# One layer of a hybrid decoder on eight cores: four score tiles, and a pair's exponentials one half-step later

## The chip, the cores and the metric

The kernel runs on the 8 cores of one Trainium2 chip, the same program on each with its own share of the tokens. The time is device microseconds of the slowest core. A core has five engines that the text names as the profile does: PE (matrix products), DVE, ACT and POOL (elementwise work) and SP (which here only issues DMAs). Each runs its own list of instructions strictly in order, and the engines meet through semaphores.

## The reference

Two groups of tokens (new prompts, and a decode sample) go through one layer: RMSNorm, one input projection that is split into q, k, v, a conformer input u (a GLU) and two sigmoid gates, banded attention with a sink beside a depthwise convolution, a gated mix, an output projection, and an MLP with squared ReLU. The part that this document is about is the attention:

```python
def _sink_attention(q, k, v, mask, sink):
    s = jnp.einsum('nqkgd,nskd->nkgqs', q, k) * ATTN_SCALE
    s = jnp.where(mask, s, NEG)
    sk = sink.reshape(1, N_KV_HEADS, GROUP, 1, 1)
    m = jnp.maximum(jnp.max(s, axis=-1, keepdims=True), sk)
    e = jnp.exp(s - m)
    den = jnp.sum(e, axis=-1, keepdims=True) + jnp.exp(sk - m)   # sink column absorbs mass
    p = (e / den).astype(v.dtype)
    return jnp.einsum('nkgqs,nskd->nqkgd', p, v)
```

A query block of 128 tokens reads its own and the previous key block, under a mask that leaves each query 128 keys. There are 16 query heads on 4 key heads of 64 channels.

## The kernel before, in words

A core has 2112 tokens, worked through as three blocks (`GROUPS`) of 5, 6 and 5 attention blocks; the first block also has a halo, the last one 64 sample tokens. A block goes through all its stages before the next starts. All dense products are made of groups of 16 matmuls into one of the PSUM banks; the result of a group is taken out of PSUM by ACT or DVE.

Everything is recorded by a small layer (`Prog`): `do(engine, ...)` appends an instruction to that engine's list and works out which semaphores it has to wait for from the names that it reads and writes. So the order of the Python calls is the order on each engine, and all instructions have the line of the recorder, L130.

The attention of a block is a side task. `run(main, side, per)` draws one dense group at a time from a main stage and after it, by a credit of about 0.8 to 1.03 a group, one half-step of `att_stage`. The main stages are the second q stage, `ub_stage(0)`, `ua_stage(1)` and `ub_stage(1)`, eight dense groups each. How their groups leave PSUM differs: in the q stage by one DVE instruction, in `ua_stage` by one ACT copy, and in both `ub_stage`s by ACT into a `ring` tile (a tanh) and then by DVE, which multiplies `ring` with the `GT` tile (`glu`). While attention runs, dense groups have four banks (ps0 to ps3), scores have two (ps4, ps5: one for each of the two key heads of a pair), transposes ps6 and the attention output ps7.

A unit (`Pair`) is one query block with two key heads of four query heads each. Its steps:

- A: the scores against its own key block into ps4 and ps5, and two ACT copies of them into the score tiles `Sp` (names sp, in TMP); the sink column (`nsk`) is put into each tile by POOL (names sk).
- B: the scores against the previous key block into the same two banks; for each key head DVE takes those that the mask selects into the score tile (COPY_PREDICATED) and forms the minimum (TENSOR_REDUCE; the scores are negated); then ACT makes four exponentials for each key head, each with its row sum, from TMP into AT (names P).
- N: DVE takes the reciprocals of the sums, POOL multiplies P by them.
- Tr: PE transposes the eight P tiles into ps6, DVE multiplies them with the two masks into PT (`AT<-ps,msk`, two instructions).
- V: PE multiplies PT with v into ps7, and ACT or DVE in turn copy that out.

The sample tokens of the last block have units of their own (`SPair`), with one exponential for each half. The half-steps of unit k are recorded in `att_stage`'s last loop in this order: V of unit k-3, A of k, N of k-1, end of the half-step; Tr of k-2, B of k, end of the half-step. There are two score tiles, one for each key head, and six P tiles in a ring of three units.

Of the kernel before, what the change touches and what calls it, by code (L numbers as in the profile page):

```python
# [154 lines left out]
def build():  # L155
    nc = bass.Bass("TRN2", target_bir_lowering=False)
    es = ExitStack()
    with es:
# [45 lines left out]
        AT = sb("AT", [128, 5168], BF16)  # L204
# [15 lines left out]
        sm = sb("sm", [128, 3, 6, 4], F32)  # L220
        ps = [es.enter_context(nc.psum_tensor(f"ps{i}", [128, 512], F32)) for i in range(8)]

        P = Prog(nc, es)
# [6 lines left out]
        gtf = GT[:, :]  # L230
        gtb = GT[:, :].bitcast(BF16)
        tf = TMP[:, :]
        Pb = [AT[:, i * 520:(i + 1) * 520].rearrange("p (g c) -> p g c", g=4) for i in range(6)]
        PT = [AT[:, 3120 + i * 1024:3120 + (i + 1) * 1024] for i in range(2)]
        atf = AT[:, :].bitcast(F32)

        seq = {}
# [271 lines left out]
        def kv_stage(G):  # L509
            ko, ks_ = G.lay["k"]  # L510
            vo, vs_ = G.lay["v"]
            nv = G.nb + 1 + (1 if G.SA else 0)
            place("R2", [("kT", ko, ko + 2 * ks_)] + [(f"v{i}", vo + i * vs_, vo + (i + 1) * vs_) for i in range(nv)])
            kst = tf[:, 1040:1424].rearrange("p (a c) -> p a c", c=192)
            vst = tf[:, 1424:1680]
            vst2 = tf[:, 1680:1936]
            s = load_slab()
            if G.SA:
                place("TMP", [("tail", 4160, 7744)])
                place("MIX", [("KcT", 0, 8192), ("vcb", 8192, 16384), ("vs8", 16384, 20480), ("qc", 20480, 21504)])  # L520
                dmas("pool", [(mxb[:, 0:4096].rearrange("p (a b w) -> p a b w", a=2, b=16), kcf[:, :, :, :])], writes=["KcT"],
                     sem="d_kc")
                dmas("pool", [(mxb[:, 4096:8192].rearrange("p (b c) -> p b c", c=256), cv.rearrange("b w c -> w b c"))],
                     writes=["vcb"], sem="d_vc")
            lo = 0 if G.HL else 128
            if not G.HL:
                do("act", "copy", ["ckT"], ["kT"], out=G.kT[:, :, 0:128], in_=ckT[:, :, :])
                do("act", "copy", ["cvt"], ["v0"], out=G.vt[:, 0, :], in_=cvt[:, :])
            cs = [(0, G.T // 2), (G.T // 2, G.T // 2)]
            tiles = list(G.tiles)  # L530
            for c0, n in cs:
                for m in range(2):
                    b = dense(s, m, n, lambda kc: G.nT[:, kc, c0:c0 + n], lambda kc: nk_(G, kc, c0, n))
                    do("act", "activation", [f"ps{b}"], ["kT"], out=G.kT[:, m, lo + c0:lo + c0 + n], in_=ps[b][:, 0:n], func=AF.Copy)
                    if G.SA and c0 + n == G.T:
                        do("act", "activation", [f"ps{b}"], ["tail"], out=kst[:, m, :], in_=ps[b][:, n - 192:n], func=AF.Copy)
                    yield
                while tiles and tiles[0][0] + tiles[0][1] <= c0 + n:
                    t0, w, src = tiles.pop(0)
                    b = bank("d")  # L540
                    vi = t0 // 128 + (0 if G.HL else 1)
                    for kc in range(16):
                        do("pe", "matmul", [f"w{s}"] + nk_(G, kc, t0, w), [f"ps{b}"], inc=(kc == 15), out=ps[b][0:w, 0:256],
                           lhsT=G.nT[:, kc, t0:t0 + w], rhs=wsl[s][:, kc, 256:512], start=(kc == 0), stop=(kc == 15))
                    do("dve", "tensor_copy", [f"ps{b}"], [f"v{vi}"], out=G.vt[0:w, vi, :], in_=ps[b][0:w, 0:256])
                    if G.SA and vi >= G.nb:
                        do("dve", "tensor_copy", [f"ps{b}"], ["tail"], out=(vst if w == 128 else vst2)[0:w, :], in_=ps[b][0:w, 0:256])
                    yield
            if G.SA:
                dmas("sp", [(k_o[:, :, :], kst), (v_o[:, :], vst), (vs_o[:, :], vst2[0:64, :])], reads=["tail"], sem="d_o3")  # L550
            if not G.last:
                do("act", "copy", ["kT"], ["ckT"], out=ckT[:, :, :], in_=G.kT[:, :, G.TP:G.TP + 128])
                do("act", "copy", [f"v{G.nb}"], ["cvt"], out=cvt[:, :], in_=G.vt[:, G.nb, :])
# [131 lines left out]
                    yield  # L685

        def att_stage(G):
            place("AT", [(f"P{i}_{g}", i * 1040, (i + 1) * 1040) for i in range(6) for g in range(4)]
                  + [(f"PT{i}", 6240 + i * 2048, 6240 + (i + 1) * 2048) for i in range(2)])
            place("TMP", [(f"{k}{i}", i * 2064, (i + 1) * 2064) for i in range(2) for k in ("sp", "sk")])  # L690
            Sp = [tf[:, i * 516:(i + 1) * 516].rearrange("p (g c) -> p g c", c=129) for i in range(2)]
            Sps = [tf[:, i * 516:i * 516 + 265] for i in range(2)]
# [32 lines left out]
            class Pair:  # L725
                def __init__(self, k, i, a):
                    self.k, self.i, self.a = k, i, a
                    self.s3 = [(k % 3) * 2 + j for j in range(2)]

                def scores(self, blk):  # L730
                    i, a = self.i, self.a
# [7 lines left out]

                def A(self):  # L740
                    self.scores(1)
                    for j in range(2):
                        b = rings["S"][j]
                        do("act", "activation", [f"ps{b}"], [f"sp{j}"], out=Sp[j][:, :, 0:128],
                           in_=ps[b][:, :].rearrange("p (g c) -> p g c", g=4), func=AF.Copy)
                    for j in range(2):
                        kv = 2 * self.a + j
                        do("pool", "tensor_copy", ["cst"], [f"sk{j}"], out=Sp[j][:, :, 128], in_=nsk[:, kv * 4:kv * 4 + 4])

                def B(self):  # L750
                    self.scores(0)
                    for j in range(2):
                        b, s3, sp = rings["S"][j], self.s3[j], Sp[j][:, :, 0:128]
                        do("dve", "copy_predicated", [f"ps{b}", "msk", f"sp{j}"], [f"sp{j}"], out=sp, mask=mpv,
                           data=ps[b][:, :].rearrange("p (g c) -> p g c", g=4))
                        if G.g == 0 and self.i == 0:
                            do("dve", "tensor_tensor", ["msk", f"sp{j}"], [f"sp{j}"], out=sp, in0=sp, in1=mad, op=ALU.add)
                        do("dve", "tensor_reduce", [f"sp{j}", f"sk{j}"], [f"nm{s3}"], out=sm[:, 0, s3, :], in_=Sp[j], axis=AX.X, op=ALU.min)
                        for g in range(4):
                            do("act", "activation", [f"sp{j}", f"sk{j}", f"nm{s3}"], [f"P{s3}_{g}", f"dn{s3}"], out=Pb[s3][:, g, 0:129],  # L760
                               in_=Sp[j][:, g, :], func=AF.Exp, scale=-1.0, bias=sm[:, 0, s3, g:g + 1],
                               accum_out=sm[:, 1, s3, g:g + 1])

                def N(self):
# [29 lines left out]

            class SUnit:
                def __init__(self, k, j, p):
                    self.p, self.s2, self.s3 = p, j, (k % 3) * 2 + j

                def S(self):
                    p, s2, s3 = self.p, self.s2, self.s3  # L800
                    rk = ["qc", "kT", "KcT"]
                    for hh in range(2):
                        b = rings["S"][hh]
                        hs = slice(hh * 64, hh * 64 + 64)
                        for a in range(2):
# [6 lines left out]
                        do("dve", "tensor_tensor", [f"ps{b}", "msk"], [f"sp{s2}"], out=Sps[s2][hs, 0:264], in0=ps[b][hs, 0:264],  # L812
                           in1=smk[hs, :], op=ALU.add)
                    do("dve", "tensor_copy", ["cst"], [f"sk{s2}"], out=Sps[s2][:, 264:265], in_=nsk[:, 16:17])
                    do("dve", "tensor_reduce", [f"sp{s2}", f"sk{s2}"], [f"nm{s3}"], out=sm[:, 0, s3, 0:1], in_=Sps[s2], axis=AX.X, op=ALU.min)
                    do("act", "activation", [f"sp{s2}", f"sk{s2}", f"nm{s3}"], [f"P{s3}_{g}" for g in range(4)] + [f"dn{s3}"],
                       out=Pb[s3][:, :, :].rearrange("p a b -> p (a b)")[:, 0:265], in_=Sps[s2], func=AF.Exp, scale=-1.0,
                       bias=sm[:, 0, s3, 0:1], accum_out=sm[:, 1, s3, 0:1])

                def N(self):  # L820
# [42 lines left out]
            class SPair:  # L863
# [6 lines left out]
                def B(self):  # L870
                    self.u[1].S()

                def N(self):
                    for u in self.u:
                        u.N()
# [20 lines left out]
            for k in range(n + 3):  # L896
# [381 lines left out]
```

How the kernel before makes its waits and increments, by code:

```python
            def run(engobj, name):  # L124
                for waits, fn, inc in self.streams[name]:
                    for s, v in waits:
                        engobj.wait_ge(self.semh[s], v)
                    if fn is None:
                        continue
                    ins = getattr(engobj, fn[0])(*fn[1], **fn[2])
                    if inc is not None:
                        ins.then_inc(self.semh[inc[0]], inc[1])
```

## Time and profile before

| | us |
|---|---|
| median of 3 runs | 3495.3 |
| lowest run | 3494.09 |
| the profiled execution | 3500.47 |
| span of its slowest core (core 2) | 3498.9 |
| PE busy in that span | 3377.9 (97%) |
| ACT busy | 821.5 (23%) |
| DVE busy | 1066.9 (30%) |
| POOL busy | 482.3 (14%) |

The span is the time from the first to the last instruction of that core; the rest of the profiled execution's time lies around it. PE is the engine with most to do, so the time that it stands still, or runs at less than its full clock, is what the other engines can cost. The profile gives that clock as a share of full speed (the granted clock).

### The profile page before, as it was taken

How to read it: one execution, taken by the hardware profiler on the slowest of the kernel's cores; microseconds unless marked ns; L12 is line 12 of the kernel's file. 1: busy time of each engine (PE TensorE's matmuls, PEld its weight loads, DVE VectorE, ACT ScalarE, POOL GpSimd, SP SyncE). 2: the span in 40 equal slices, each digit the busy share in tenths (PEclk: the TensorE clock that was granted, in tenths of full speed). 3: DMA queues.
4: the chain of work that ended last, by engine and by line, in shares of the span. 5: the costliest groups of instructions: out<-in, count | busy, mean ns of one | idle time of the engine just before them, and what ended most of it. 6: DMA issues, size and time to landing. Idle time of an engine off the chain costs nothing.

```text
span 3498.9 us, 62212 instructions; the slowest of 8 cores (3487.0 to 3498.9 us)
## 1 busy us (share of the span) xinstructions
PE 3377.9 (97%) x24208; PEld 2189.3 (63%) x24208; DVE 1066.9 (30%) x1963; ACT 821.5 (23%) x1877; POOL 482.3 (14%) x604
## 2 busy tenths in 40 slices
PE   7899999999999889999999999998799999999997
PEld 4567777777776445666666666665466666666664
DVE  2434132222234444222222222346441322222223
ACT  2442132111101453113210111113441132110103
POOL 0221030011011223003001110121130030000003
PEclk9999999999999999999999999999899999999998
DMA  8866686677688474556566655688665666555563
GB/s 172 146 127 128 136 168 121 125 148 155 129 174 180 101 148 92 117 112 139 107 123 133 133 114 113 137 159 162 148 127 121 125 145 132 118 121 115 103 121 91
DMA packets 83232, 460.62 MB, mean 132 GB/s; under 512 B 7520, under 2 KB 39904, under 8 KB 61536
## 3 DMA queue, kind: packets, MB, share of 16 engines
q0 software_dynamic: 27520, 351.48, 54.5%
q1 hardware_dynamic: 55424, 105.17, 10.3%
q8 instruction: 197, 3.23, 0.4%
q14 instruction: 91, 0.75, 0.1%
HBM read 784.43 MB, written 31.49 MB: 233 GB/s over the span
## 4 chain that ended last, share of the span: by engine, by line
PE 90%; DVE 3%; ACT 3%; issue 2%; DMA 1%; POOL 0%; SPq 0%; ACTq 0%; DVEq 0%; POOLq 0%
PE ps L130 90%; ACT AT L130 2%; DVE R L130 1%; DMA MIX<-xm 1%; DVE TMP L130 1%; DVE AT L130 1%; ACT TMP L130 0%; DVE sm L130 0%; POOL R L130 0%; ACT R L130 0%; ACT ring L130 0%; SPq L130 0%; ACTq L127 0%; DVEq L127 0%; ACT L130 0%
## 5 line engine op out<-in xcount | busy, mean ns | idle before, releaser
L130 PE MATMUL ps<-N,w 128*128 128x384 bf16 (+3 forms) x11712 | 1802.1, 316 | 0.7 <-issue 0.7
L130 PEld LDWEIGHTS ps<-N,w 128*128 128x128 bf16 x11712 | 1145.4, 99 | 630.8 <-issue 18.2
L130 PE MATMUL ps<-MIX,w 128*128 128x320 bf16 (+2 forms) x4608 | 688.8, 313 | 0.0
L130 PEld LDWEIGHTS ps<-MIX,w 128*128 128x128 bf16 x4608 | 450.9, 98 | 236.5
L130 PE MATMUL ps<-GT,w 128*128 128x320 bf16 (+2 forms) x3072 | 459.4, 313 | 0.0
L130 DVE SCALAR_TENSOR_TENSOR ring<-ps,TMP 128x320 f32<-128x320 f32 (+2 forms) x384 | 200.7, 524 | 678.9 <-PE ps L130 677.2
L130 DVE TENSOR_TENSOR R<-ps,R 128x320 f32<-128x320 f32 (+2 forms) x384 | 201.4, 524 | 674.9 <-PE ps L130 674.7
L130 PEld LDWEIGHTS ps<-GT,w 128*128 128x128 bf16 x3072 | 300.6, 98 | 157.9 <-issue 0.2
L130 POOL TENSOR_TENSOR TMP<-TMP 128x320 f32<-128x320 f32 (+2 forms) x222 | 209.6, 948 | 406.0 <-ACT TMP L130 406.0
L130 PE MATMUL ps<-R,w 128*128 128x320 bf16 (+2 forms) x1536 | 232.2, 312 | 3.2 <-ACT R L130 3.2
L130 DVE SCALAR_TENSOR_TENSOR GT<-GT,ps 128x320 f32<-128x320 f32 (+2 forms) x192 | 99.5, 520 | 398.6 <-PE ps L130 387.9
L130 ACT ACTIVATE GT<-ps,hbg 128x320 f32<-128x320 f32 (+2 forms) x192 | 105.8, 553 | 446.2 <-PE ps L130 446.2
L130 ACT ACTIVATE GT<-ring 128x320 bf16<-128x320 f32 (+2 forms) x192 | 95.3, 496 | 481.4 <-DVE ring L130 481.4
L130 ACT ACTIVATE TMP<-R 128x320 f32<-128x320 f32 (+2 forms) x240 | 114.9, 488 | 394.6 <-DVE R L130 391.3
L130 ACT ACTIVATE MIX<-ring 128x320 bf16<-128x320 f32 (+2 forms) x192 | 94.9, 496 | 466.0 <-DVE ring L130 465.9
L130 PEld LDWEIGHTS ps<-R,w 128*128 128x128 bf16 x1536 | 150.0, 98 | 83.4 <-issue 5.1
L130 ACT ACTIVATE AT<-TMP,sm 128x129 bf16<-128x129 f32 (+1 forms) x264 | 107.4, 407 | 135.7 <-DVE sm L130 117.1
L130 POOL DMA_DIRECT2D w<-w_dn x48 | 25.9, 540 | 710.4 <-PE ps L130 710.4
L130 POOL DMA_DIRECT2D w<-w_up x48 | 26.3, 549 | 620.9 <-PE ps L130 602.3
L130 DVE SCALAR_TENSOR_TENSOR R<-ps,R 128x320 f32<-128x320 f32 (+2 forms) x96 | 50.4, 525 | 176.9 <-PE ps L130 176.9
L130 ACT ACTIVATE N<-R,vec 128x320 bf16<-128x320 f32 (+2 forms) x96 | 56.4, 588 | 195.8 <-DVE R L130 195.8
L130 POOL DMA_DIRECT2D w<-w_in x45 | 25.1, 557 | 450.6 <-PE ps L130 397.4
(104 smaller groups left out, 1413.4 us busy)
## 6 DMA issues: line engine op xcount, KB each, us to landing
w<-w_up POOLq DMA_DIRECT2D x48, 2048.0 KB, 16.1
w<-w_dn POOLq DMA_DIRECT2D x48, 2048.0 KB, 15.3
w<-w_in POOLq DMA_DIRECT2D x45, 2048.0 KB, 15.7
w<-w_ac POOLq DMA_DIRECT2D x12, 2048.0 KB, 15.9
w<-w_out POOLq DMA_DIRECT2D x12, 2048.0 KB, 16.3
AT<-xm SPq DMA_DIRECT2D x32, 384.0 KB, 9.5
AT<-xm SPq DMA_DIRECT2D x32, 352.0 KB, 8.5
MIX<-uscr SPq DMA_DIRECT2D x52, 167.0 KB, 6.3
```

Source lines behind the costliest of these rows:

```text
L130: ins = getattr(engobj, fn[0])(*fn[1], **fn[2])
```

## The change

There are four score tiles in place of two, so that a unit's exponentials need not be done before the next unit's scores are copied. The exponentials leave B and become a step of their own, E. In the loop, E of unit k-1 stands behind A of unit k, and N of unit k-1 behind B of unit k. The P tiles become four, in a ring of two units. The sink column is written only where a tile does not hold it already: once for each score tile and half of the heads, and again where a sample unit has overwritten it. To make room in TMP, the staging of the last block's k and v outputs moves to GT and a new tile `tl`.

```diff
@@ att_stage @@
-            place("TMP", [(f"{k}{i}", i * 2064, (i + 1) * 2064) for i in range(2) for k in ("sp", "sk")])
+            place("TMP", [(f"{k}{i}", i * 2064, (i + 1) * 2064) for i in range(4) for k in ("sp", "sk")])
...
-                    self.s3 = [(k % 3) * 2 + j for j in range(2)]
+                    self.s3 = [(k % 2) * 2 + j for j in range(2)]
...
                 def A(self):
                     self.scores(1)
-                    for j in range(2):
+                    for j, s3 in enumerate(self.s3):
                         b = rings["S"][j]
-                        do("act", "activation", [f"ps{b}"], [f"sp{j}"], out=Sp[j][:, :, 0:128],
+                        do("act", "activation", [f"ps{b}"], [f"sp{s3}"], out=Sp[s3][:, :, 0:128],
                            in_=ps[b][:, :].rearrange("p (g c) -> p g c", g=4), func=AF.Copy)
-                    for j in range(2):
                         kv = 2 * self.a + j
-                        do("pool", "tensor_copy", ["cst"], [f"sk{j}"], out=Sp[j][:, :, 128], in_=nsk[:, kv * 4:kv * 4 + 4])
+                        if sunk.get(s3) != kv:
+                            sunk[s3] = kv
+                            do("pool", "tensor_copy", ["cst"], [f"sk{s3}"], out=Sp[s3][:, :, 128], in_=nsk[:, kv * 4:kv * 4 + 4])
...
+                def E(self):
+                    for s3 in self.s3:
                         for g in range(4):
-                            do("act", "activation", [f"sp{j}", f"sk{j}", f"nm{s3}"], [f"P{s3}_{g}", f"dn{s3}"], out=Pb[s3][:, g, 0:129],
-                               in_=Sp[j][:, g, :], func=AF.Exp, scale=-1.0, bias=sm[:, 0, s3, g:g + 1],
+                            do("act", "activation", [f"sp{s3}", f"sk{s3}", f"nm{s3}"], [f"P{s3}_{g}", f"dn{s3}"], out=Pb[s3][:, g, 0:129],
+                               in_=Sp[s3][:, g, :], func=AF.Exp, scale=-1.0, bias=sm[:, 0, s3, g:g + 1],
                                accum_out=sm[:, 1, s3, g:g + 1])
...
                 if k < n:
                     units[k].A()
                 if 0 <= k - 1 < n:
-                    units[k - 1].N()
+                    units[k - 1].E()
                 yield
...
                     units[k - 2].Tr()
                 if k < n:
                     units[k].B()
+                if 0 <= k - 1 < n:
+                    units[k - 1].N()
                 yield
```

The list of PE is the same in both kernels. ACT's list in the first block's `ub_stage(0)` read like this before; TMP<-ps are the score copies, AT,sm<-TMP,sm the exponentials, ring<-ps the dense groups:

```order
L130 ACTIVATE TMP<-ps4 128x4x128
L130 ACTIVATE TMP<-ps5 128x4x128
L130 ACTIVATE ring0<-ps2 128x336
L130 ACTIVATE AT,sm<-TMP,sm 128x129 x8
L130 ACTIVATE ring1<-ps3 128x336
```

The same place on ACT now:

```order
L130 ACTIVATE TMP<-ps4 128x4x128
L130 ACTIVATE TMP<-ps5 128x4x128
L130 ACTIVATE AT,sm<-TMP,sm 128x129 x8
L130 ACTIVATE ring0<-ps2 128x336
L130 ACTIVATE ring1<-ps3 128x336
```

The eight exponentials, which are now those of the unit before, moved from behind the dense group that follows the score copies to directly behind the copies.

DVE's list in the same stage before, from the reciprocals of one unit to the second dense group of the step:

```order
L130 RECIPROCAL sm<-sm 128x4 x2
L130 SCALAR_TENSOR_TENSOR R2<-ring0,GT 128x336
L130 TENSOR_TENSOR AT<-ps6,msk 128x1024 x2
L130 COPY_PREDICATED TMP<-msk,ps4 128x4x128
L130 TENSOR_REDUCE sm<-TMP 128x4
L130 COPY_PREDICATED TMP<-msk,ps5 128x4x128
L130 TENSOR_REDUCE sm<-TMP 128x4
L130 SCALAR_TENSOR_TENSOR R2<-ring1,GT 128x336
```

The same place on DVE now:

```order
L130 SCALAR_TENSOR_TENSOR R2<-ring0,GT 128x336
L130 TENSOR_TENSOR AT<-ps6,msk 128x1024 x2
L130 COPY_PREDICATED TMP<-msk,ps4 128x4x128
L130 TENSOR_REDUCE sm<-TMP 128x4
L130 COPY_PREDICATED TMP<-msk,ps5 128x4x128
L130 TENSOR_REDUCE sm<-TMP 128x4
L130 RECIPROCAL sm<-sm 128x4 x2
L130 SCALAR_TENSOR_TENSOR R2<-ring1,GT 128x336
```

The reciprocals moved from the head of the step to behind its last reduction, and POOL's products, which wait for them, with them.

## Rows read from the trace of the kernel before

**Rows 1.** Busy time by stretch: PE, PEld, DVE, ACT, POOL; granted clock, DMA.

```profile
106.13:128.86 22.73, 18.98 (x169) 12.55 (x166) 11.91 (x24) 12.01 (x39) 3.86 (x8) 1.00 0.95 126
128.86:159.01 30.15, 25.18 (x216) 15.92 (x213) 16.29 (x31) 18.22 (x64) 8.58 (x14) 1.00 0.80 168
159.01:190.15 31.14, 26.42 (x215) 16.27 (x213) 17.82 (x31) 18.01 (x63) 8.05 (x14) 0.95 0.80 163
190.15:219.50 29.35, 25.70 (x187) 15.63 (x185) 14.54 (x27) 13.21 (x45) 6.76 (x9) 0.94 0.57 105
...
1149.00:1175.93 26.93, 24.00 (x180) 13.20 (x178) 13.24 (x25) 12.88 (x43) 4.74 (x8) 0.94 0.41 74
1175.93:1213.52 37.59, 30.31 (x231) 17.30 (x228) 19.99 (x37) 22.80 (x81) 8.43 (x15) 0.95 0.30 57
1213.52:1245.93 32.41, 28.20 (x228) 16.00 (x225) 19.26 (x33) 19.67 (x69) 10.05 (x15) 1.00 0.91 183
1245.93:1282.74 36.81, 29.24 (x205) 16.15 (x201) 17.93 (x32) 17.28 (x59) 8.11 (x12) 0.95 0.40 80
...
2370.30:2403.11 32.81, 27.68 (x215) 16.27 (x213) 20.34 (x38) 17.31 (x58) 7.57 (x15) 0.90 1.05 205
2403.11:2442.91 39.80, 33.31 (x241) 18.48 (x239) 25.70 (x62) 14.84 (x52) 6.98 (x10) 0.87 0.55 96
2442.91:2473.58 30.67, 29.22 (x319) 18.38 (x315) 16.02 (x57) 20.03 (x71) 5.06 (x11) 0.94 0.75 162
2473.58:2518.17 44.59, 32.33 (x217) 17.59 (x213) 24.67 (x46) 17.62 (x62) 8.58 (x13) 0.87 0.57 114
```

**Rows 2.** What PE waited for in the whole span: total, times, longest.

```profile
PE ps L130 <- ACT TMP L130: 34.4, 38, 2.9
...
PE ps L130 <- DVE AT L130: 19.9, 14, 4.8
```

**Rows 3.** Timeline of one unit, second block, `ub_stage(0)`: start, duration, instruction, idle before.

```profile
1201.50 1.08 ACT L130 ACTIVATE TMP<-ps 128x512 f32<-128x512 f32 x2
...
1202.02 2.04 POOL L130 TENSOR_TENSOR AT<-AT,sm 128x512 bf16<-128x512 bf16 x2 [0.95 <-DVE sm L130]
...
1202.24 0.21 PE L130 MATMUL ps<-R 64*128 64x128 bf16 x1 [1.79 <-ACT TMP L130]
...
1203.13 1.33 DVE L130 SCALAR_TENSOR_TENSOR R<-ring,GT 128x384 bf16<-128x384 f32 x1 [1.20 <-ACT ring L130]
...
1203.24 4.14 PE L130 MATMUL ps<-N,w 128*128 128x384 bf16 x16
...
1204.39 1.27 DVE L130 TENSOR_TENSOR AT<-ps,msk 128x1024 bf16<-128x1024 bf16 x2
...
1205.59 0.71 DVE L130 COPY_PREDICATED TMP<-msk,ps 128x512 f32<-128x512 int16 x1
...
1207.08 0.72 DVE L130 COPY_PREDICATED TMP<-msk,ps 128x512 f32<-128x512 int16 x1
...
1207.31 0.41 ACT L130 ACTIVATE AT<-TMP,sm 128x129 bf16<-128x129 f32 x1 [4.35 <-DVE sm L130]
1207.31 0.62 PE L130 MATMUL ps<-AT,R 128*64 128x512 bf16 x4
...
1207.87 0.46 PE L130 MATMUL ps<-R 64*128 64x128 bf16 x8
...
1208.26 2.77 PE L130 MATMUL ps<-N,w 128*128 128x384 bf16 x16
...
1210.87 0.61 PE L130 MATMUL ps<-idb,AT 128*128 128x128 bf16 x8
...
1211.62 0.47 ACT L130 ACTIVATE ring<-ps 128x384 f32<-128x384 f32 x1
...
1211.99 1.07 ACT L130 ACTIVATE TMP<-ps 128x512 f32<-128x512 f32 x2
...
1212.19 0.56 DVE L130 SCALAR_TENSOR_TENSOR R<-ring,GT 128x384 bf16<-128x384 f32 x1 [3.53 <-ACT ring L130]
```

More of the change, by code:

```diff
@@ L203, in build @@
         TMP = sb("TMP", [128, 2304], F32)
-        AT = sb("AT", [128, 5168], BF16)
+        AT = sb("AT", [128, 4128], BF16)
+        tl = sb("tl", [128, 512], F32)
         PTn = [sb(f"PTn{i}", [128, 128], BF16) for i in range(2)]
@@ L219, in build @@
         cuT = sb("cuT", [128, 8, 32], BF16)
-        sm = sb("sm", [128, 3, 6, 4], F32)
+        sm = sb("sm", [128, 3, 4, 4], F32)
         ps = [es.enter_context(nc.psum_tensor(f"ps{i}", [128, 512], F32)) for i in range(8)]
@@ L232, in build @@
         tf = TMP[:, :]
-        Pb = [AT[:, i * 520:(i + 1) * 520].rearrange("p (g c) -> p g c", g=4) for i in range(6)]
-        PT = [AT[:, 3120 + i * 1024:3120 + (i + 1) * 1024] for i in range(2)]
+        Pb = [AT[:, i * 520:(i + 1) * 520].rearrange("p (g c) -> p g c", g=4) for i in range(4)]
+        PT = [AT[:, 2080 + i * 1024:2080 + (i + 1) * 1024] for i in range(2)]
         atf = AT[:, :].bitcast(F32)
@@ L513, in kv_stage @@
             place("R2", [("kT", ko, ko + 2 * ks_)] + [(f"v{i}", vo + i * vs_, vo + (i + 1) * vs_) for i in range(nv)])
-            kst = tf[:, 1040:1424].rearrange("p (a c) -> p a c", c=192)
-            vst = tf[:, 1424:1680]
-            vst2 = tf[:, 1680:1936]
+            kst = gtf[:, 2816:3200].rearrange("p (a c) -> p a c", c=192)
+            vst = tl[:, 0:256]
+            vst2 = tl[:, 256:512]
             s = load_slab()
             if G.SA:
-                place("TMP", [("tail", 4160, 7744)])
+                place("GATES", [("tail", 11264, 12800)])
                 place("MIX", [("KcT", 0, 8192), ("vcb", 8192, 16384), ("vs8", 16384, 20480), ("qc", 20480, 21504)])
@@ L546, in kv_stage @@
                     if G.SA and vi >= G.nb:
-                        do("dve", "tensor_copy", [f"ps{b}"], ["tail"], out=(vst if w == 128 else vst2)[0:w, :], in_=ps[b][0:w, 0:256])
+                        do("dve", "tensor_copy", [f"ps{b}"], ["tl"], out=(vst if w == 128 else vst2)[0:w, :], in_=ps[b][0:w, 0:256])
                     yield
             if G.SA:
-                dmas("sp", [(k_o[:, :, :], kst), (v_o[:, :], vst), (vs_o[:, :], vst2[0:64, :])], reads=["tail"], sem="d_o3")
+                dmas("sp", [(k_o[:, :, :], kst), (v_o[:, :], vst), (vs_o[:, :], vst2[0:64, :])], reads=["tail", "tl"], sem="d_o3")
             if not G.last:
@@ L687, in att_stage @@
         def att_stage(G):
-            place("AT", [(f"P{i}_{g}", i * 1040, (i + 1) * 1040) for i in range(6) for g in range(4)]
-                  + [(f"PT{i}", 6240 + i * 2048, 6240 + (i + 1) * 2048) for i in range(2)])
-            place("TMP", [(f"{k}{i}", i * 2064, (i + 1) * 2064) for i in range(2) for k in ("sp", "sk")])
-            Sp = [tf[:, i * 516:(i + 1) * 516].rearrange("p (g c) -> p g c", c=129) for i in range(2)]
-            Sps = [tf[:, i * 516:i * 516 + 265] for i in range(2)]
+            place("AT", [(f"P{i}_{g}", i * 1040, (i + 1) * 1040) for i in range(4) for g in range(4)]
+                  + [(f"PT{i}", 4160 + i * 2048, 4160 + (i + 1) * 2048) for i in range(2)])
+            place("TMP", [(f"{k}{i}", i * 2064, (i + 1) * 2064) for i in range(4) for k in ("sp", "sk")])
+            Sp = [tf[:, i * 516:(i + 1) * 516].rearrange("p (g c) -> p g c", c=129) for i in range(4)]
+            Sps = [tf[:, i * 516:i * 516 + 265] for i in range(4)]
+            sunk = {}
             mpv = msk[:, 0, :].bitcast(mybir.dt.int16).unsqueeze(1).broadcast_to([128, 4, 128])
@@ L747, in A @@
                         kv = 2 * self.a + j
-                        do("pool", "tensor_copy", ["cst"], [f"sk{j}"], out=Sp[j][:, :, 128], in_=nsk[:, kv * 4:kv * 4 + 4])
+                        if sunk.get(s3) != kv:
+                            sunk[s3] = kv
+                            do("pool", "tensor_copy", ["cst"], [f"sk{s3}"], out=Sp[s3][:, :, 128], in_=nsk[:, kv * 4:kv * 4 + 4])
                 def B(self):
                     self.scores(0)
-                    for j in range(2):
-                        b, s3, sp = rings["S"][j], self.s3[j], Sp[j][:, :, 0:128]
-                        do("dve", "copy_predicated", [f"ps{b}", "msk", f"sp{j}"], [f"sp{j}"], out=sp, mask=mpv,
+                    for j, s3 in enumerate(self.s3):
+                        b, sp = rings["S"][j], Sp[s3][:, :, 0:128]
+                        do("dve", "copy_predicated", [f"ps{b}", "msk", f"sp{s3}"], [f"sp{s3}"], out=sp, mask=mpv,
@@ L755, in B @@
                            data=ps[b][:, :].rearrange("p (g c) -> p g c", g=4))
                         if G.g == 0 and self.i == 0:
-                            do("dve", "tensor_tensor", ["msk", f"sp{j}"], [f"sp{j}"], out=sp, in0=sp, in1=mad, op=ALU.add)
-                        do("dve", "tensor_reduce", [f"sp{j}", f"sk{j}"], [f"nm{s3}"], out=sm[:, 0, s3, :], in_=Sp[j], axis=AX.X, op=ALU.min)
+                            do("dve", "tensor_tensor", ["msk", f"sp{s3}"], [f"sp{s3}"], out=sp, in0=sp, in1=mad, op=ALU.add)
@@ L796, in __init__ @@
                 def __init__(self, k, j, p):
-                    self.p, self.s2, self.s3 = p, j, (k % 3) * 2 + j
+                    self.p, self.s2, self.s3 = p, j, (k % 2) * 2 + j
                 def S(self):
@@ L811, in S, with E @@
                                rhs=kS[hs, a, :, p, :], start=True, stop=True)
-                        do("dve", "tensor_tensor", [f"ps{b}", "msk"], [f"sp{s2}"], out=Sps[s2][hs, 0:264], in0=ps[b][hs, 0:264],
+                        do("dve", "tensor_tensor", [f"ps{b}", "msk"], [f"sp{s3}"], out=Sps[s3][hs, 0:264], in0=ps[b][hs, 0:264],
                            in1=smk[hs, :], op=ALU.add)
[L814 to L817, printed above, removed]
+                    sunk[s3] = -1
+                    do("dve", "tensor_copy", ["cst"], [f"sk{s3}"], out=Sps[s3][:, 264:265], in_=nsk[:, 16:17])
+                    do("dve", "tensor_reduce", [f"sp{s3}", f"sk{s3}"], [f"nm{s3}"], out=sm[:, 0, s3, 0:1], in_=Sps[s3], axis=AX.X, op=ALU.min)
+                def E(self):
+                    s3 = self.s3
+                    do("act", "activation", [f"sp{s3}", f"sk{s3}", f"nm{s3}"], [f"P{s3}_{g}" for g in range(4)] + [f"dn{s3}"],
+                       out=Pb[s3][:, :, :].rearrange("p a b -> p (a b)")[:, 0:265], in_=Sps[s3], func=AF.Exp, scale=-1.0,
                        bias=sm[:, 0, s3, 0:1], accum_out=sm[:, 1, s3, 0:1])
@@ L871, in B, with E @@
                     self.u[1].S()
+                def E(self):
+                    for u in self.u:
+                        u.E()
                 def N(self):
```

1 line of the change is left out of this document (added).

## The prediction, made before the changed kernel ran

> **What bounds the kernel now.** I read the busy times first: PE works for 97% of the span (the table above), so only time in which PE stands still or runs below full clock can be won. Cutting the span into stretches shows where that is, and I cut the attention of each block into the four dense stages that it runs beside: second q stage, ub0, ua1, ub1, one row each, three blocks [rows 1]. The length of a row less its PE time is PE's idle time: 3.75, 4.97, 4.72 and 3.65 us in the first block, 2.93, 7.28, 4.21 and 7.57 in the second, 5.13, 6.49, 1.45 and 12.26 in the third, 64.4 us in all. The granted clock stands in the same rows; one less the clock, times the length, is what PE lost by running at 1.2 instead of 2.4 GHz, about 25 us, most of it in the third block (0.87 in two stretches). So attention costs some 89 us beyond PE's work, 2.5% of the run, and the change can't win more than that.
>
> Next I asked what PE waits for. Score copies by ACT come first, 34.4 us in 38 waits; then DVE's masked transposes, 19.9 us in 14, one of 4.8 [rows 2]. The timeline of one unit says why [rows 3]. ACT copies a unit's scores at 1201.50. PE, which wants the same two banks for the previous key block, has waited 1.79 us for that. Behind it come DVE's ring product (1203.13), the masked transposes (1204.39) and the selects (1205.59, 1207.08). ACT has nothing that it may do and sits for 4.35 us until the minimum is there, does eight exponentials from 1207.31 to 1211.62, one dense copy into ring, and only at 1211.99 the next unit's score copies. That is a loop of 10.5 us, in which ACT idles 4.35 and PE waits because the exponentials stand ahead of the next copies. And a wait has a sequel: the 16 matmuls behind this one took 4.14 us, those of the next dense group 2.77 [rows 3], so 1.4 us more went at the lower clock.
>
> **The change, part by part.** *Exponentials behind the next score copies.* PE's list is unchanged, so its work is too. In the q stage and ua1 nothing on DVE ahead of the selects waits for ACT. With the durations of [rows 3]: copies 1.08, exponentials 4.31, two or three dense copies of about 0.5 make some 6.8 us of ACT for a unit, no longer with a wait for DVE inside. PE needs 0.56 for V, 2 x 0.39 for scores, 0.61 for the transposes and 2.3 groups of 2.61, together 7.9 us. So PE becomes the longer side, and score copies are ready a dense group before PE returns to the banks. These six stretches now hold 22.2 us of idle time and, by the clock column, 8.3 us of lost clock (0.06 x 26.93, 0.10 x 32.81, 0.05 x 31.14, 0.06 x 30.67). I leave 5 us, a quarter of a microsecond for each of some 20 units, for what is late next (the transposes, below): -25.5 us.
>
> In ub0 and ub1 it is different, and this is the heart of the sum. There the dense group that follows the score copies leaves by ACT's ring copy and DVE's ring product, and ACT now reaches that ring copy only behind the eight exponentials. DVE, in order, holds the masked transposes and the selects behind the ring product; the next unit's scores wait for the selects, because they use those banks. The new loop, from the end of one unit's own-block scores to the next: copies 1.08, exponentials 4.31 (1207.31 to 1211.62), ring copy and handover 0.57 (1211.62 to 1212.19), ring product 0.56, masked transposes 1.20 (1204.39 to 1205.59), both selects 2.21 (1205.59 to 1207.80), scores 0.46: 10.4 us, against 10.5 now. The wait for score copies goes, and waits for masked transposes (about 2 us) and selects (about 1.5 us) take its place. By stretch: in ub0 the first block has three units in 30.15 us, 10.05 each; at 10.4, and one of them with two dense groups ahead of the masked transposes (0.47 + 0.56 more), it comes to 32.2, +2. The second has 3.5 units in 37.59; 3.5 x 10.4 + 1.0 is 37.4, nothing. The third has four in 39.80, two of them sample units without the eight exponentials, which I put at 7.5 us, near PE's own need: 2 x 10.4 + 2 x 7.5 is 35.8, -4. ub0 together: -2 us.
>
> ub1 starts with one or two such loops and ends with the drain, in which no new scores come. Its excess now (idle plus clock) is 5.4, 9.4 and 18.1 us. In the new order the last pair's exponentials still hold up the ring copy and so the masked transposes of the pair before, and the last products and masks stand in a row; from the rows I find about 5 us of waits in a drain, and 2.5 us (10.4 less 7.9) in each binding loop. That gives 5, 7.5 and 10: -10 us.
>
> *Lower clock behind new waits.* Waits of 2 us did bring the lower clock in some places and not in others. In the middle of ub0 and ub1 a slow dense group hides behind the exponentials; at the ends and where two dense groups stand together it doesn't. I charge six blocks of 1.4 us: +8. (Bounds: none, and all 24 units of both stages, +34.)
>
> *Reciprocals and products half a step later.* DVE now reaches them behind the last reduction, and POOL's two products take 2.04 us [rows 3], while the transposes that need them still come one step later: the slack shrinks from a step and a half to one. In a ua1 loop I get the product's end at 9.9 and PE's arrival at 10 to 10.5, so a few tenths at worst; that is the 5 us left above. In ub they are covered by the ring.
>
> On their timing the trace and the skill can be compared. Under the product at 1202.02 the ring product took 1.33 us, without one 0.56 [rows 3]. The Trainium skill, page SBUF — State Buffer, section "SBUF: two separate sides", says that a DVE instruction with two SBUF inputs and a GpSimd instruction that reads SBUF exclude one another for a whole instruction. By that rule the product now meets the second ring product of a step instead of the first; were that on the loop, 0.77 x 13 loops would add 10 us, but three microseconds of DVE slack lie behind it, and I add nothing.
>
> *Sink column, four tiles, staging.* POOL's sink copies wait for the exponentials today, but nothing on PE's path waits for POOL there: nothing won. Should DVE's minimum wait for one of the copies that are left, it costs a few tenths, eight times in a block. Four P tiles are enough, since the transposes that free a tile stand on PE before the scores whose copies precede the new exponentials. GT has a hole of 1536 bytes behind the ua tiles, so the staging waits for nothing new.
>
> **Sum.** -25.5 - 2 - 10 + 8 = -29.5 us. The profiled execution (3500.47 us) lies 5.2 us above the median, so 3471 there and 3466 beside the median of 3495.3.
>
> **Rivals.**
> - *The ring loop eats it.* If the exponentials ahead of the ring copy make each of the 13 or 14 binding loops 2.2 us longer than reckoned (handovers, a second ring copy, the clock in every loop), the win is gone: 3495. For it: five engine handovers in my sum have no slack. Against: the same durations rebuild today's loop to 0.1 us.
> - *Most of it goes.* If the masked transposes don't wait as I say, or the drains close up, 55 of the 89 us go: 3440. For it: 19.9 us of waits for them now [rows 2], which I leave almost whole. Against: DVE's order, which puts them behind the ring product.
> - *Slower: the transposes wait for the late products.* At PE's second half-step in q and ua1, PE would stand for the rest of POOL's 2.04 us in each unit. It decides from 0.9 us for each of the 32 pairs (29.5 / 32); with all of 2.04 exposed it is +65 - 29.5, so 3531, and with 1.4 us 3511. Against: DVE has no wait ahead of the reciprocals in those stages.
> - *It doesn't move.* The lists show the copies ahead of the exponentials on ACT; I give this nothing.
>
> **Chances.** My sum 0.62, the ring loop 0.18, most of it 0.14, slower 0.06. The range: my sum with its clock bounds (none to +34, the upper part being the ring rival's) and the better part of both neighbours, 3440 to 3492. Two per cent, about what a measurement of this kernel can tell from no change, is 70 us: faster than 3425 needs four fifths of the 89 us, 0.05; slower than 3565 is beyond even the exposed products, 0.02; between them 0.93.
>
> **What would show it.** In the profile of the changed kernel PE's waits for score copies (34.4 us) should fall below 8, those for masked transposes rise above their 19.9 [rows 2], to some 30, and waits for selects by about as much; ACT should no longer sit before its exponentials for 4 us in each pair. The q and ua1 stretches should shrink by 3 to 6 us each, ub0 of the first and second block hardly. Units in ub0 should follow each other by 10 to 11 us. I am wrong if ub0 shrinks by 5 us or more in the first two blocks, if PE waits for POOL's products by more than 10 us, or if the clock in ub0 falls below 0.87.

## The result, and the profile after

| | us |
|---|---|
| runs of the changed kernel | 3459.99, 3460.25, 3462.6 |
| ratio to the kernel before | 0.9903, 95% interval 0.9875 to 0.9932 |
| forecast | 3466 (ratio 0.9916), range 3440 to 3492 |
| profiled execution, before and after | 3500.47, 3459.99 |
| span of its slowest core, before and after | 3498.9 (core 2), 3458.4 (core 3) |

The change makes the kernel faster by 1.0%, inside the forecast range and within what I had called no change. A fourth run of the changed kernel (3776.24 us) and two of the four of the kernel before beside it (3666.56 and 4109.14) fell into a slower state of the chip and are left out, as such runs are in all experiments below, so the ratio rests on 3494.09 and 3495.3 for the kernel before. Between the profiled executions the gain is 40.5 us, because that of before lay 5.2 us above its median; the sum of the forecast was made between these two and said 29.5.

First the same twelve stretches as [rows 1], in the changed kernel (start and end, length, then busy time and count of PE, PEld, DVE, ACT and POOL, the granted clock, the DMA share and GB/s); four rows to a block, in the order second q stage, ub0, ua1, ub1:

```profile
106.09:126.17 20.08, 18.60 (x168) 12.36 (x165) 10.73 (x21) 10.42 (x32) 2.03 (x2) 1.00 0.97 126
126.17:156.88 30.71, 26.29 (x217) 16.26 (x213) 16.63 (x32) 18.39 (x65) 7.23 (x9) 0.94 0.85 176
156.88:185.63 28.75, 26.38 (x216) 16.49 (x213) 15.48 (x30) 18.27 (x64) 6.96 (x9) 0.94 0.81 165
185.63:214.93 29.30, 25.45 (x187) 15.35 (x185) 15.82 (x31) 15.46 (x54) 7.71 (x8) 0.94 0.59 113
...
1141.62:1163.66 22.04, 22.04 (x180) 12.55 (x178) 12.85 (x23) 12.28 (x40) 2.03 (x2) 1.00 0.59 104
1163.66:1199.31 35.65, 30.67 (x232) 17.29 (x229) 17.70 (x37) 21.80 (x76) 9.41 (x11) 0.95 0.33 60
1199.31:1227.70 28.39, 28.00 (x228) 16.08 (x225) 16.95 (x32) 21.12 (x73) 6.96 (x9) 1.00 0.80 164
1227.70:1261.92 34.22, 28.37 (x204) 15.64 (x201) 16.71 (x35) 18.53 (x63) 9.90 (x10) 0.98 0.62 127
...
2348.89:2377.61 28.72, 25.05 (x213) 15.20 (x212) 20.35 (x40) 17.38 (x58) 5.14 (x9) 1.00 1.07 211
2377.61:2411.79 34.18, 29.88 (x238) 16.95 (x238) 22.55 (x63) 15.90 (x56) 8.31 (x9) 0.90 0.84 147
2411.79:2439.89 28.10, 27.30 (x322) 17.78 (x315) 15.07 (x54) 17.36 (x61) 3.14 (x7) 1.00 0.85 178
2439.89:2477.57 37.68, 28.44 (x217) 16.21 (x213) 21.27 (x48) 20.39 (x73) 9.93 (x10) 1.00 0.67 133
```

Read them in pairs with [rows 1]: length less PE time is PE's idle time, and one less the clock, times the length, is what the lower clock cost. Summed over the three blocks, in us:

| stretch | length before, after | change | forecast | idle before, after | lost to the clock before, after |
|---|---|---|---|---|---|
| q | 82.5, 70.8 | -11.6 | } -25.5 | 11.8, 5.2 | 4.9, 0.0 |
| ua1 | 94.2, 85.2 | -9.0 | } with q | 10.4, 3.6 | 3.4, 1.7 |
| ub0 | 107.5, 100.5 | -7.0 | -2 | 18.7, 13.7 | 7.1, 7.0 |
| ub1 | 110.8, 101.2 | -9.6 | -10 | 23.5, 18.9 | 9.4, 2.4 |
| all | 395.0, 357.8 | -37.2 | -37.5, and +8 for the clock | 64.4, 41.4 | 24.7, 11.2 |

Of the 37.2 us, some 23 are idle time and 13.5 clock. The other 3.3 us of the 40.5 lie outside the attention, most of them (2.8) between the first block's and the second's.

PE's waits over the whole span of the changed kernel (total, times, longest), which answer to [rows 2]:

```profile
PE ps L130 <- DVE AT L130: 18.7, 17, 3.0
PE ps L130 <- DVE TMP L130: 14.5, 17, 1.8
...
PE ps L130 <- POOL AT L130: 4.0, 6, 1.2
```

The row of 34.4 us for ACT's score copies has gone from the list altogether. The masked transposes (DVE AT) are where they were, the selects (DVE TMP) rose from 9.1 us in 13 waits, and POOL's products (POOL AT) are new, with 4.0.

Last, one unit of the second block's ub0 in the changed kernel, which answers to [rows 3] (start, duration, instruction, idle before it and who ended that):

```profile
1175.14 1.09 ACT L130 ACTIVATE TMP<-ps 128x512 f32<-128x512 f32 x2 [1.93 <-PE ps L130]
...
1175.41 0.53 DVE L130 SCALAR_TENSOR_TENSOR R<-ring,GT 128x384 bf16<-128x384 f32 x1
1175.65 2.19 POOL L130 TENSOR_TENSOR AT<-AT,sm 128x512 bf16<-128x512 bf16 x2 [8.80 <-DVE sm L130]
...
1176.11 0.41 ACT L130 ACTIVATE AT<-TMP,sm 128x129 bf16<-128x129 f32 x1
...
1180.42 0.47 ACT L130 ACTIVATE ring<-ps 128x384 f32<-128x384 f32 x1
...
1181.06 0.56 DVE L130 SCALAR_TENSOR_TENSOR R<-ring,GT 128x384 bf16<-128x384 f32 x1 [4.52 <-ACT ring L130]
1181.54 1.28 DVE L130 TENSOR_TENSOR AT<-ps,msk 128x1024 bf16<-128x1024 bf16 x2
...
1182.37 0.38 PE L130 MATMUL ps<-AT,R 128*64 128x512 bf16 x1 [0.97 <-DVE AT L130]
1182.73 0.72 DVE L130 COPY_PREDICATED TMP<-msk,ps 128x512 f32<-128x512 int16 x1
...
1185.03 0.38 PE L130 MATMUL ps<-R 64*128 64x128 bf16 x7 [1.22 <-DVE TMP L130]
...
1185.47 1.09 ACT L130 ACTIVATE TMP<-ps 128x512 f32<-128x512 f32 x2 [1.22 <-PE ps L130]
```

This is the forecast loop, piece by piece: copies, then at once the exponentials (no wait for the minimum ahead of them, where there were 4.35 us), only then the ring copy at 1180.42; DVE has stood 4.52 us for that and holds the masked transposes and selects behind the ring product; PE waits 0.97 for the first and 1.22 for the second. From copies to copies it is 10.33 us (forecast 10.4, before 10.5). The idle side has moved: it was ACT that waited for DVE, now DVE waits for ACT.

### The profile page after: what moved, and what is told of

The parts are those of the page before. It is cut to its first block, busy times and chain, and to the rows that moved or that the text cites. A ratio compares the mean times of both kernels' runs of the same rounds, so it can differ in the third digit from the quotient of the medians.

```text
span 3458.4 us, 62077 instructions; the slowest of 8 cores (3449.2 to 3458.4 us)
## 1 busy us (share of the span) xinstructions
PE 3359.6 (97%) x24208; PEld 2183.5 (63%) x24208; DVE 1050.2 (30%) x1963; ACT 824.6 (24%) x1877; POOL 475.1 (14%) x564
## 4 chain that ended last, share of the span: by engine, by line
PE 89%; DVE 3%; DMA 2%; issue 2%; ACT 2%; POOL 1%; SPq 0%; DVEq 0%; ACTq 0%; POOLq 0%
PE ps L130 89%; DMA w<-w_in 1%; ACT AT L130 1%; DVE TMP L130 1%; DVE R L130 1%; DMA MIX<-xm 1%; POOL R L130 1%; DVE AT L130 1%; SPq L130 0%; ACT TMP L130 0%; DMA R<-sscr 0%; ACT R L130 0%; ACT ring L130 0%; POOL AT L130 0%; DVE sm L130 0%
## 5 line engine op out<-in xcount | busy, mean ns | idle before, releaser
L130 POOL TENSOR_TENSOR AT<-AT,sm 128x512 bf16<-128x512 bf16 x64 | 68.2, 1084 | 250.9 <-DVE sm L130 239.6
```

What stands on the lines that cost most here:

```text
L130: ins = getattr(engobj, fn[0])(*fn[1], **fn[2])
```

## The experiments

The theory: the gain is the order alone. In q and ua1 PE becomes the longer side; in the ub stages a unit's eight exponentials ahead of the ring copy make a new loop about as long as the old one. Rivals: part of the gain comes from the four tiles or from the sink column (fewer POOL copies); or the move of N matters by itself.

**The old order on the new tiles** (`e1_old_order`). Four tiles and the single sink write stay, the loop goes back:

```diff
                 if 0 <= k - 1 < n:
-                    units[k - 1].E()
+                    units[k - 1].N()
                 yield
...
                 if k < n:
                     units[k].B()
-                if 0 <= k - 1 < n:
-                    units[k - 1].N()
+                    units[k].E()
```

> Four score tiles, four P tiles and the sink column written once, but the old order of steps: a unit's exponentials directly behind its own selects, reciprocals and products a half-step after that. My theory: the win is the order alone, so this runs like the kernel before, 3495 us (3489 to 3501), with PE's waits for score copies back at 30 to 35 us. Rival, that free tiles or fewer sink copies on POOL give a part of it: 3470 to 3485.

Measured: 3492.43 to 3494.26 us, ratio 0.9989, interval 0.9978 to 0.9999. PE's waits in this kernel:

```profile
PE ps L130 <- ACT TMP L130: 34.3, 41, 2.9
...
PE ps L130 <- DVE AT L130: 18.3, 16, 4.8
...
PE ps L130 <- DVE TMP L130: 8.9, 13, 1.2
```

In these three rows that is the kernel before to a microsecond or two ([rows 2], and 9.1 us for the selects). So the order brings the gain; in the old order tiles and sink column alone are worth at most 0.2% (up to 8 us, 4 by the ratio's middle).

**The sink column written for each unit** (`e2_sink_each`), as before the change, with the new order and four tiles:

```diff
-                        if sunk.get(s3) != kv:
+                        if True:
```

> The changed kernel with the sink column written for every unit and key head again, as before, and all else as changed. My theory: nothing on PE's path waits for these small POOL copies, so 3461 us (3456 to 3466). Rival, that POOL's queue mattered (the products stand behind the sink copies): 5 to 15 us slower, with PE's waits for POOL's products above the 4.0 us of the changed kernel.

Measured: ratio 0.9913 (0.9898 to 0.9929), runs of 3464.64 to 3468.0 us, some 6 us above the changed kernel's. The intervals of the two ratios overlap, so I ran both again on one chip:

> The changed kernel once more, as the yardstick on the same chip for the next three: 3458 to 3465 us, 0.989 to 0.992 of the kernel before.

> The changed kernel with the sink column written for every unit, beside the changed kernel on one chip, since the first look left 0 to 8 us open. My theory, that nothing on PE's path waits for these copies: within 2 us of the changed kernel. Rival, which the first look favours a little: 3 to 8 us slower, because POOL's products stand behind copies that wait for the exponentials of two units before.

The changed kernel gave 3458.76, 3460.45 and 3461.93 (ratio 0.9898, 0.988 to 0.9916), the other 3464.37 to 3468.2 in five runs (0.9916, 0.9902 to 0.9931). The intervals of the ratios still overlap, but side by side on one chip no run of the one reaches into the other's, so the sink copies do cost some 6 us in the new order, and the theory that they cost nothing falls. PE's waits for POOL's products don't tell the two apart: 5.3 us in both profiles with the copies, 4.0 and 5.1 in those without.

Three places can be named if the traces of all eight cores, two profiles of each kernel, are cut at the same PE instructions (PE's list is the same in both). Some 80 us behind the second block's attention PE waits 1.08 us for an ACT result (`R`) with the copies, on all 16 cores, and on none without them: 1.5 us. The first dense group behind the first block's attention runs at the lower clock on 14 of 16 cores with the copies and on 2 of 16 without: 1.3 us on average. The first one behind the second block's does so on 10 and on 4: 0.6 us. This row is of the repeated kernel with the copies:

```profile
214.05 4.02 PE L130 MATMUL ps<-N,w 128*128 128x320 bf16 x16
```

and this the same group, behind the first block, in the changed kernel:

```profile
214.93 2.35 PE L130 MATMUL ps<-N,w 128*128 128x320 bf16 x16
```

The wait ahead of both is the same (1.75 and 1.74 us for the masked transposes), so what tips the clock there is not settled. The three places make 3.4 us of the 5.3 by which the mean spans of the two kernels differ. The rest stays open, and so does the way from a sink copy to these places.

**Exponentials behind the dense group** (`e3_exp_after_dense`). If in the ub loop it is the exponentials ahead of the ring copy that set the length, then moving E from the end of the first half-step to the head of the second puts that half-step's dense group, and so its ring copy, in front of them:

```diff
                 if k < n:
                     units[k].A()
-                if 0 <= k - 1 < n:
-                    units[k - 1].E()
                 yield
+                if 0 <= k - 1 < n:
+                    units[k - 1].E()
                 if G.SA and k in (1, 4):
```

> The changed kernel with the exponentials of unit k-1 one dense group later still: at the head of the second half-step, so that the ring copy of the dense group behind the score copies stands ahead of them on ACT. My theory: in ub0 and ub1 the loop of 10.3 us was exponentials, ring copy, ring product, masked transposes, selects; with the ring copy free of the exponentials it falls to PE's 8 us or so, some 13 loops at 2.0 to 2.4 us: 3428 to 3440 us, ub0 of the second block from 35.7 to about 30 us, waits for masked transposes from 18.7 to below 9 us. Rival, that these waits come from DVE's own load or from the late products: 3455 to 3475, with the waits moved to the products, which come later here.

Measured: 3431.26 and 3430.89, ratio 0.9812 (0.9791 to 0.9833). PE's waits in this kernel:

```profile
PE ps L130 <- DVE TMP L130: 8.2, 15, 1.0
...
PE ps L130 <- DVE AT L130: 5.0, 4, 2.0
PE ps L130 <- POOL AT L130: 4.4, 10, 1.0
```

The masked transposes fell from 18.7 to 5.0 us, and the waits for POOL's products hardly rose (4.0 to 4.4), so the rival falls. The second block's ub0, ua1 and ub1 in it, columns as above:

```profile
1149.87:1179.65 29.78, 28.31 (x231) 16.42 (x228) 17.73 (x38) 19.84 (x69) 9.41 (x11) 1.00 0.38 72
1179.65:1207.40 27.75, 27.75 (x228) 15.97 (x224) 17.20 (x32) 21.36 (x77) 6.96 (x9) 1.00 0.85 181
1207.40:1238.16 30.76, 27.51 (x203) 15.48 (x201) 16.99 (x35) 18.99 (x66) 9.97 (x10) 1.00 0.66 130
```

Beside the changed kernel (35.65, 28.39, 34.22) that is -5.9, -0.6 and -3.5. Over all three blocks, by the median of the eight cores, ub0 lost 15.0 us, ub1 13.5, ua1 1.1 and q nothing: the gain is where the theory has it, in the two ub stages. And the clock of the second block reads 1.00 in all three, where ub0 stood at 0.95. One unit of that ub0:

```profile
1160.42 1.09 ACT L130 ACTIVATE TMP<-ps 128x512 f32<-128x512 f32 x2
...
1163.21 0.49 ACT L130 ACTIVATE ring<-ps 128x384 f32<-128x384 f32 x1 [1.71 <-PE ps L130]
...
1163.60 0.40 ACT L130 ACTIVATE AT<-TMP,sm 128x129 bf16<-128x129 f32 x1
1163.88 0.56 DVE L130 SCALAR_TENSOR_TENSOR R<-ring,GT 128x384 bf16<-128x384 f32 x1 [2.06 <-ACT ring L130]
...
1164.35 1.28 DVE L130 TENSOR_TENSOR AT<-ps,msk 128x1024 bf16<-128x1024 bf16 x2
...
1167.86 0.38 PE L130 MATMUL ps<-R 64*128 64x128 bf16 x7 [0.47 <-DVE TMP L130]
```

ACT now waits 1.71 us, but for PE, and takes the group out at 1163.21; the exponentials run from 1163.60 under DVE's masked transposes and selects. The next score copies start at 1168.75, so the loop is 8.33 us, in place of 10.33. This version beats both kernels.

> The kernel with the exponentials behind the dense group's ring copy once more, for an interval beside the changed kernel: my theory 3426 to 3436 us, 0.979 to 0.983 of the kernel before.

Again 3433.09, 3433.56 and 3433.05, ratio 0.982 (0.9803 to 0.9838).

**Reciprocals and products early** (`e4_norm_early`). N directly behind E, as early as it can be, to see whether the later N of the change costs anything or its place helps:

```diff
                 if 0 <= k - 1 < n:
                     units[k - 1].E()
+                    units[k - 1].N()
                 yield
...
-                if 0 <= k - 1 < n:
-                    units[k - 1].N()
                 yield
```

> The changed kernel with the reciprocals and products of unit k-1 directly behind its exponentials, in the first half-step, where DVE reaches them before the dense group's product and the selects. My theory: DVE then stands for ACT's eight exponentials in every unit, so the selects come about 2 us later in the second q stage and ua1 (20 units, +30 to +40 us) and about 1 us in ub0 and ub1 (+10): 3495 to 3512 us. Rival, that only the products' lateness counts: the 4.0 us of waits for them go, 3455 to 3460.

Measured: 3503.88 to 3506.38 us, ratio 1.0024 (1.0013 to 1.0034), so the whole gain of the change is gone and a little more. PE's waits in it:

```profile
PE ps L130 <- DVE TMP L130: 34.8, 27, 4.8
PE ps L130 <- DVE AT L130: 26.9, 28, 2.8
```

and in DVE's own waits the row that was 0.5 us in one wait in the changed kernel, and 42.9 in 30 before:

```profile
DVE sm L130 <- ACT AT L130: 142.5, 61, 4.1
```

The reciprocals wait for the row sums of exponentials that ACT is still making, and DVE holds masked transposes and selects of the other units behind them. There are no waits of PE for POOL's products here, and they are 4.0 us in the changed kernel: by PE's waits that is what the later N costs, and its late place is a condition of the gain.

**Four exponentials in place of eight** (`e5_four_exp`). The changed kernel's order, but each ACT instruction makes two heads at once. This leaves out a part of the softmax: two heads share a minimum and a row sum. It halves the block's instructions and leaves all else as it is (DVE gets one tiny copy more for each key head, which isn't shown here):

```diff
-                        for g in range(4):
+                        for g in (0, 2):
...
-                               in_=Sp[s3][:, g, :], func=AF.Exp, scale=-1.0, bias=sm[:, 0, s3, g:g + 1],
+                               in_=Sp[s3][:, g:g + 2, :], func=AF.Exp, scale=-1.0, bias=sm[:, 0, s3, g:g + 1],
...
```

> The changed kernel in its own order, with four exponentials for each unit in place of eight: each takes two query heads at once, with the minimum and the sum of the first of them for both, so part of the softmax is left out. ACT's block falls from 4.3 to some 2.4 us. My theory, that in ub0 and ub1 this block stands in the loop and in the second q stage and ua1 it does not: 13 loops and the drains at 1.5 to 1.9 us, 3432 to 3442 us, with the q and ua1 stretches within 1 us of the changed kernel. Rival, that DVE's own load sets the ub loops: 3452 us or more. Second rival, that ACT also limits q and ua1: these shrink by 2 us or more each.

Measured: 3440.76, 3441.74, 3457.98, 3456.28, ratio 0.9874 (0.9847 to 0.9901). The first two lie in the forecast range, the last two 14 us or more above it: there two cores alone are longer (6 and 7, then 4 and 5; mean granted clock 0.985 or 0.986 on them, 0.992 or more on the other six), and why stays open. The profiled one is the lowest. Its second block, ub0, ua1 and ub1:

```profile
1157.86:1189.22 31.36, 28.41 (x231) 16.44 (x228) 21.69 (x45) 17.69 (x51) 9.80 (x11) 1.00 0.38 68
1189.22:1217.52 28.30, 28.04 (x228) 15.98 (x225) 18.07 (x38) 14.37 (x40) 7.01 (x9) 1.00 0.83 175
1217.52:1249.29 31.77, 27.52 (x203) 15.48 (x200) 21.30 (x43) 14.04 (x39) 10.01 (x10) 1.00 0.64 126
```

Against the changed kernel ub0 loses 4.3 us and ub1 2.5, ua1 0.1. ACT has 6.8 us less to do in this ua1 (21.12 to 14.37), and that buys nothing there: ACT is no longer on the path. In ub it is, by the length of the exponentials; PE's waits for the masked transposes fell to 6.4 us, those for POOL's products rose to 9.6. Over all three blocks, by the median of the eight cores, ub0 lost 10.1 us and ub1 9.2; q gained 0.8. But ua1 lost 3.2, most of it in the first block (28.75 to 26.35 us on the profiled cores, the clock from 0.94 to 1.00), so the forecast of within 1 us missed there. In the changed kernel that ua1 opens with the last loop of ub0: the ring copy of its last dense group stands behind exponentials until 158.72, and PE waits 1.79 us for the selects at 164.11, which this version doesn't have. An exponential of twice the columns takes 0.51 us (0.40 for one head), so the block is about 2.4 us long (1169.39 to 1171.78 in one unit) in place of 4.3.

## Where the prediction held, and the step that failed

*The mechanism* held in the main. PE's waits for score copies went (34.4 us to none, forecast below 8), ACT's waits for the minimum ahead of the exponentials nearly so (117.1 us in 37 waits to 8.7 in 4), q and ua1 took the larger part of the gain, and the ub loop came out at 10.33 us for 10.4. The order does it: with the old order the gain is gone (the first experiment), though some 6 us of it need the single sink write as well (the second). The exponentials ahead of the ring copy are what still holds up the ub stages (the third and the fifth).

*Sizes.* The forecast was nearly 6 us too high beside the measured median (3460.25), and 11 too high between the profiled executions. The 11 are these terms:

- Lower clock behind new waits: +8 was charged as a term of its own, and it is the step that failed. It was charged on ub0 and ub1, and the clock's loss there didn't rise by 8 us but fell by 7: in ub0 it stayed (7.1 and 7.0), in ub1 it went from 9.4 to 2.4. What is left of it is already in the lengths of the next points. PE's timeline of the second block's ub0 shows why it isn't paid twice.

```profile
1174.70 0.38 PE L130 MATMUL ps<-R 64*128 64x128 bf16 x7 [1.22 <-DVE TMP L130]
1175.01 2.77 PE L130 MATMUL ps<-N,w 128*128 128x384 bf16 x16
...
1185.34 4.45 PE L130 MATMUL ps<-N,w 128*128 128x384 bf16 x16
...
1193.21 0.69 PE L130 MATMUL ps<-AT,R 128*64 128x512 bf16 x4
...
1195.38 0.38 PE L130 MATMUL ps<-R 64*128 64x128 bf16 x7 [1.22 <-DVE TMP L130]
```

  After a single wait of 1.22 us the group behind it is at full speed (2.77). After three waits close together (0.97, 0.22 and 1.22, the loop shown in the result section) it takes 4.45, though after 1.39, 0.22 and 1.22 in the third block's ub1 it is at full speed again (2.56 for 352 columns). But the loop is set by ACT and DVE: in the slow one the masked transposes at 1193.21 simply don't wait, and from 1174.70 to 1185.03 to 1195.38 it is 10.33 and 10.35 us. The prediction had a slow group hidden in the middle of a stage and charged it for the ends. At the ends it came sometimes: behind the longest wait of the third block's ub1 (2.01 us) the dense group is at full speed, behind that of the second block's (1.84 us) it takes 3.92 us for 2.77, on four of the eight cores of this run and on none of the repeated one:

```profile
1261.92 3.92 PE L130 MATMUL ps<-N,w 128*128 128x384 bf16 x16
```

- q and ua1: -20.6 for -25.5. I left 5 us of idle time and clock, and 10.4 are left (8.7 and 1.7), so the term was too good by 5: selects, a wait for a weight tile of 1.9 us, and POOL.
- ub0: -7.0 for -2. By block +0.6, -1.9 and -5.6, for +2, 0 and -4. The loop was right, and each block came out 1.5 to 1.9 us below its figure, so what I put on top of it (1 us for the doubled dense group in the first two blocks, 7.5 us for a sample unit) was too much; which of it, the rows don't part.
- ub1: -9.6 for -10.
- Outside the stretches: -3.3 for nothing. 1.7 of them are the first dense group behind the first block, which on the profiled core took 4.02 us before and 2.35 after, behind the same wait; it was slow on three of eight cores before and on two after, so this part looks like chance. The sink column, priced at nothing, is worth some 6 us in the new order by the second experiment and its repeat. Whether any of the other 1.6 us are its, isn't shown.

So 5 too good, 5 and 8 and 3.3 too bad: part of it cancelled, and the near hit owes something to that.

*What it would show.* The waits for masked transposes didn't rise from 19.9 to some 30, they fell to 18.7. The mechanism that I gave for them is in the timeline, but not in each loop: of the three loops of the second block's ub0 only one has them (0.97 and 0.22 us), because PE comes to them later in the others, behind a slow group or behind the first two dense groups of the stage, and a wait is 1.1 us on average (18.7 / 17), not 2. Selects rose, by 5.4 us and not by 10. Of the six q and ua1 stretches, which were to shrink by 3 to 6 us each, three did (4.9, 4.1 and 4.0) and three fell short (2.7, 2.4 and 2.6). The three signs against me stayed away: ub0 shrank by less than 5 us in the first two blocks, waits for POOL's products are 4.0 us, and the clock in ub0 is 0.94, 0.95 and 0.90.

*The rivals.* "The ring loop eats it" and "slower by late products" are excluded by the measured time. The late products' place in the order costs little (4.0 us of waits); it is the early place that costs (the fourth experiment). "Most of it goes" (3440) isn't what happened with this order, but its time lies open to the next one: with the exponentials behind the dense group the kernel takes 3431 to 3434 us.

*The collision on the SBUF port.* The prediction had weighed it and added nothing; the sum was right to leave it out, for in the new place it showed nearly no cost. The ring products of this shape in the changed kernel (count, busy time, mean ns, idle before):

```profile
L130 DVE SCALAR_TENSOR_TENSOR R<-ring,GT 128x384 bf16<-128x384 f32 x16 | 9.0, 565 | 35.7 <-ACT ring L130 35.5
```

The mean was 821 ns before the change. In the changed timeline DVE's product starts at 1175.41 and POOL's at 1175.65, and DVE takes 0.53 us. In the kernel with four exponentials two extra tiny copies on DVE turn the order round:

```profile
1169.19 2.37 POOL L130 TENSOR_TENSOR AT<-AT,sm 128x512 bf16<-128x512 bf16 x2 [7.84 <-DVE sm L130]
1169.28 1.38 DVE L130 SCALAR_TENSOR_TENSOR R<-ring,GT 128x384 bf16<-128x384 f32 x1
```

POOL starts first, by 0.09 us, and the ring product takes 1.38 us. It is so throughout: on the profiled core of the changed kernel the 15 ring products that started some 0.23 us ahead of POOL's first product took 0.48 to 0.53 us, and on that of the kernel with four exponentials the 13 that started about 0.1 us behind it took 1.32 to 1.38. That agrees with the rule (Trainium skill, page SBUF — State Buffer, section "SBUF: two separate sides") that of the two the one that starts first has the shared ports for its whole instruction and the other is blocked. So in this kernel a quarter of a microsecond decides who pays.

## What to carry to other kernels

On an engine that works strictly in order, put a long block that others need late behind the short copies that others need now: first behind the score copies (1.0%), then also behind the next dense group's ring copy (1.8%), with no instruction added. After such a move ask which short instruction now stands behind the block, and what a third engine holds behind that one; and keep what waits for the block's results (here the reciprocals) behind everything that doesn't, because 142.5 us of such waits on DVE undid the whole gain. Where waits become shorter, price the clock that they cost by several rows, not by one bad one.

## What the hardware showed that I had not expected

- The clock's loss in the attention more than halved (24.7 to 11.2 us) although PE still stood for 41.4 us there. With PE idle for 1.5 us in a stretch of 29.8 the granted clock read 1.00; with 5.0 in 35.65 it read 0.95, and in the third block's ub0 with 4.3 in 34.18 it was 0.90. Idle time alone doesn't order these rows: the third block's ub1 has 9.2 in 37.68 and reads 1.00.
- After the same wait of 1.75 us the same 16 matmuls took 2.35 us on some cores (granted clock 1.00) and about 4.0 on others (0.57 over 3.95 us), in one run of one kernel. What decides isn't shown.
- An exponential with its row sum costs 0.40 us and 0.19 for reading the sum, for 129 columns, and 0.51 and 0.19 for 258. Twice the columns cost a fifth more, so by these two sizes (an estimate) the part that doesn't grow with the columns is most of the eight exponentials' 4.3 us.
